# Grouped-query scores in a hybrid diffusion backbone: two 64-row matmuls of a key tile become two 128-row matmuls with zero-padded keys

## The diff under test

Mixer B's keys (context and own) are kept in two copies. Copy 0 holds head 0 in partitions 0 to 63 and zeros below; copy 1 holds zeros and head 1 in partitions 64 to 127. A score matmul of B then takes all 128 partitions of a copy and of the query tile; the heads come one after the other, all key tiles of head 0 first. GpSimd writes the zeros once a layer, VectorE copies each half of a key tile to its copy, and the DMA of the context keys is split in two. Mixers A and C are as before.

```diff
--- before.py
+++ after.py
@@ -55,6 +55,7 @@
 
 QOFF, KOFF, VOFF, OOFF = 0, 4096, 9216, 24192
 QBOFF, KBOFF, VBOFF = 16896, 20992, 22272
+KB1OFF = 14496
 NP = 6
 CTXW = {"A": (0, 4, 512), "B": (512, 1, 128), "C": (640, 4, 512)}
 MIXES = ("A", "B", "C")
@@ -497,6 +498,10 @@
             o = KBOFF if mix == "B" else KOFF + j * 1280
             return arena[:, o + c0: o + c1]
 
+        def KB_padded(x, c0, c1):
+            o = KB1OFF if x else KBOFF
+            return arena[:, o + c0:o + c1]
+
         def V_heads(mix, kt, n):
 
             o, w, c = {"A": (VOFF + kt * 520, 130, 128), "B": (VBOFF + kt * 132, 66, 64), "C": (VOFF + kt * 528, 66, 64)}[mix]
@@ -689,7 +694,7 @@
                     pe.wait_ge(EVD.sem, EVD.at("P", l, "C", "q", st.j, st.qp))
                     pe.wait_ge(KRD.sem, KRD.at("P", l, "C", "k", st.j, 1))
                 if st.g == 0:
-                    pe.wait_ge(s_ck[MIXES.index(mix)], 16 * (l + 1))
+                    pe.wait_ge(s_ck[MIXES.index(mix)], (32 if mix == "B" else 16) * (l + 1))
             cbias = mix == "C" and st.parts[0][0] < 8
             if cbias:
                 if st.qp == 0 and STEPS[i - 1].parts[0][0] == 9:
@@ -700,6 +705,13 @@
                     t = ECt(2 * st.j + x, u0, u0 + 128)
                     b = bass.AP(t.tensor, t.offset, [list(t.ap[0]), [128, 2], [1, 256]])
                     pe.matmul(ps[:, 2 * (i % 2) + x, :], identb[:, :], b, start=True, stop=False)
+            if mix == "B":
+                for x in range(2):
+                    for kt, q0, n, o in st.parts:
+                        mm = pe.matmul(ps[:, 2 * (i % 2) + x, o:o + n], KB_padded(x, kt * 128, (kt + 1) * 128),
+                                       QT(mix, st.j, st.qp * 512 + q0, st.qp * 512 + q0 + n), start=True, stop=True)
+                mm.then_inc(SCD.sem, SCD.done((l, i)))
+                return
             for kt, q0, n, o in st.parts:
                 stop = not cbias or o + n == 512
                 for x in range(2):
@@ -1350,7 +1362,11 @@
                     dve.tensor_tensor(out=stage_of(sn), in0=rf[:, 1, :], in1=rf[:, 3, :], op=ALU.mult).then_inc(
                         FIN.sem, FIN.done(name))
                     dve.wait_ge(FIN.sem, FIN.at(*name))
-                    dve.tensor_copy(out=KT("B", 0, c0, c1), in_=stage_of(sn)).then_inc(KRD.sem, KRD.done(name))
+                    if h == 0:
+                        dve.wait_ge(ONE.sem, ONE.at("zeros", l))
+                    dve.tensor_copy(out=KB_padded(0, c0, c1)[0:64, :], in_=stage_of(sn)[0:64, :])
+                    dve.tensor_copy(out=KB_padded(1, c0, c1)[64:128, :], in_=stage_of(sn)[64:128, :]).then_inc(
+                        KRD.sem, KRD.done(name))
 
         def dve_stream(dve, l):
             for n in range(NS + 8):
@@ -1485,9 +1501,15 @@
             elif l:
                 pool.wait_ge(MMD.sem, MMD.at("E", l - 1, 7, 1))
             o = KBOFF if mix == "B" else KOFF
-            dst = arena[:, o:o + nj * 1280].rearrange("p (j n) -> p j n", j=nj)[:, :, 1024:1280]
-            pool.dma_start(out=dst, in_=ckT_d[l, row:row + nj * 128, :].rearrange("(j p) k -> p j k", p=128)).then_inc(
-                s_ck[m], 16)
+            if mix == "B":
+                for x in range(2):
+                    p = slice(64 * x, 64 * x + 64)
+                    pool.dma_start(out=KB_padded(x, 1024, 1280)[p, :], in_=ckT_d[l, row + 64 * x:row + 64 * x + 64, :]).then_inc(
+                        s_ck[m], 16)
+            else:
+                dst = arena[:, o:o + nj * 1280].rearrange("p (j n) -> p j n", j=nj)[:, :, 1024:1280]
+                pool.dma_start(out=dst, in_=ckT_d[l, row:row + nj * 128, :].rearrange("(j p) k -> p j k", p=128)).then_inc(
+                    s_ck[m], 16)
             for t in range(2):
                 heads, c = (4, 128) if mix == "A" else (vn // 64, 64)
                 pool.dma_start(out=V_heads(mix, 8 + t, heads),
@@ -1499,6 +1521,13 @@
                 pool.wait_ge(DVS.sem, DVS.at("consts"))
             pool.tensor_copy(out=V_one(mix, 8 * a, 10 * a), in_=cones[:, 0:2 * a].unsqueeze(2)).then_inc(
                 ONE.sem, ONE.done((l, mix)))
+
+        def pool_zeros(pool, l):
+
+            pool.wait_ge(ONE.sem, ONE.at(l, "A"))
+            pool.memset(KB_padded(0, 0, 1280)[64:128, :], 0.0).then_inc(ONE.sem, ONE.done(("zero", l)))
+            pool.wait_ge(ONE.sem, ONE.at("zero", l))
+            pool.memset(KB_padded(1, 0, 1280)[0:64, :], 0.0).then_inc(ONE.sem, ONE.done(("zeros", l)))
 
         def pool_bias(pool, l, j):
 
@@ -1521,6 +1550,7 @@
                 if b[0] == "kv":
                     pool.wait_ge(MMD.sem, MMD.at("V", l, "A", 2))
                     pool_context(pool, l, "A")
+                    pool_zeros(pool, l)
                 if b == ("q", l, "B"):
                     pool_context(pool, l, "B")
                 if b == ("q", l, "C"):
```

## The computation

```python
HB, KVB, DB = 8, 2, 64            # query heads, key heads, head size
DEC_SEQ, PAST_LEN = 1024, 256     # latent keys, context keys

def blocked_attention(q, k, v):   # q (B, Sq, Hkv, G, D), k (B, Sk, Hkv, D)
    scale = D ** -0.5
    def one_block(qblk):
        s = jnp.einsum('bqhgd,bkhd->bhgqk', qblk, k, preferred_element_type=jnp.float32) * scale
        p = jax.nn.softmax(s, axis=-1).astype(v.dtype)
        return jnp.einsum('bhgqk,bkhe->bqhge', p, v)
    ...

def gqa_attention(q, k, v):
    B, Sq = q.shape[:2]
    o = blocked_attention(q.reshape(B, Sq, KVB, HB // KVB, DB), k, v)
    return o.reshape(B, Sq, OUT_B)

kb = apply_axial_rope(rmsnorm(kb, g_knorm[l]), rope)
ob = gqa_attention(qb, jnp.concatenate([kb, cache_b_k[:, l]], axis=1),
                   jnp.concatenate([vb, cache_b_v[:, l]], axis=1))
```

## The kernel as it stood

| | us |
|---|---|
| runs | 2919.9, 3221.23, 3347.3 |
| profiled execution, slowest core | 2915.3 |
| TensorE matmul busy | 2789.2 (96%) |
| TensorE weight load busy | 1367.0 (47%) |
| ScalarE busy | 1546.0 (53%) |
| VectorE busy | 1328.3 (46%) |
| GpSimd busy | 146.0 (5%) |
| score matmuls (L707), all mixers | 339.7, in 2560 matmuls |

### One profiled run, no edit

One profiled execution on the slowest core, in us unless ns is written; L12 is line 12 of the kernel. 1 busy time (PEld: TensorE's weight loads), 2 busy tenths in 40 slices (PEclk: granted clock), 3 DMA queues, 4 the chain that ended last, 5 costly groups with the idle time before them and its releaser, 6 DMA issues.

```text
span 2915.3 us, 57701 instructions; the slowest of 8 cores (2907.2 to 2915.3 us)
## 1 busy us (share of the span) xinstructions
PE 2789.2 (96%) x21024; PEld 1367.0 (47%) x21024; DVE 1328.3 (46%) x2263; ACT 1546.0 (53%) x1971; POOL 146.0 (5%) x282
## 2 busy tenths in 40 slices
PE   1899999999999999999999999999999999999998
PEld 0355544444455544444445554444444555444443
DVE  0665444532277444453146735445216654445312
ACT  1698862431279874253048897235206988625311
POOL 0000000000010000000000000000001000000000
PEclk9999999999999999999999999999999999999999
DMA  9375164444365544433447436344434751244432
GB/s 193 84 124 110 44 109 77 80 82 78 69 130 98 102 86 77 87 73 73 75 92 137 87 76 108 66 80 87 73 73 102 126 108 49 53 79 75 87 73 73
DMA packets 80748, 259.09 MB, mean 89 GB/s; under 512 B 21600, under 2 KB 30944, under 8 KB 61536
## 3 DMA queue, kind: packets, MB, share of 16 engines
q0 software_dynamic: 50912, 207.18, 41.2%
q1 hardware_dynamic: 29568, 48.23, 4.6%
HBM read 420.59 MB, written 41.94 MB: 159 GB/s over the span
## 4 chain that ended last, share of the span: by engine, by line
PE 88%; DVE 4%; issue 3%; ACT 2%; SPq 1%; DMA 1%; DVEq 0%; ACTq 0%
PE psall L886 15%; PE psall L899 15%; PE psall L832 11%; PE psall L748 9%; PE psall L707 8%; PE psall L802 7%; PE psall L842 6%; PE psall L870 4%; PE psall L642 3%; PE psall L813 2%; PE psall L702 2%; PE psall L594 1%; SPq L1541 1%; DMA xT_s<-xT 1%; PE psall L792 1%
## 5 line engine op out<-in xcount | busy, mean ns | idle before, releaser
L1012 ACT ACTIVATE pring<-psall,sm_s 128x1024 bf16<-128x1024 f32 x480 | 524.6, 1118 | 92.0 <-PE psall L707 84.9
L899 PE MATMUL psall<-arena,wring 128*128 128x512 bf16 x2048 | 452.5, 379 | 0.0
L886 PE MATMUL psall<-hT_s,wring 128*128 128x512 bf16 x2048 | 444.0, 379 | 0.0
L1009 ACT ACTIVATE pring<-psall 128x1024 bf16<-128x1024 f32 x384 | 390.4, 1024 | 50.5 <-PE psall L707 45.4
L748 PEld LDWEIGHTS psall<-arena,pring 128*128 128x128 bf16 x6912 | 346.0, 98 | 145.8 <-issue 53.2
L748 PE MATMUL psall<-arena,pring 128*128 128x65 bf16 (+1 forms) x6912 | 407.6, 203 | 6.9 <-DVE raw L1254 3.0
L832 PE MATMUL psall<-hT_s,wring 128*128 128x512 bf16 x1536 | 362.8, 379 | 0.0
L934 ACT ACTIVATE sqb<-xT_s 128x512 bf16<-128x512 f32 x144 | 89.8, 626 | 498.7 <-DVE xT_s L1401 443.7
L707 PE MATMUL psall<-arena 64*128 64x256 bf16 (+1 forms) x2560 | 339.7, 314 | 11.5 <-ACT pring L1009 6.4
L1068 ACT ACTIVATE rf<-psall,sm_s 128x512 f32<-128x512 f32 x192 | 131.9, 687 | 356.8 <-PE psall L832 356.7
L886 PEld LDWEIGHTS psall<-hT_s,wring 128*128 128x128 bf16 x2048 | 200.4, 98 | 241.8 <-issue 1.3
(11 more groups left out here) (108 smaller groups left out, 2336.6 us busy)
## 6 DMA issues: line engine op xcount, KB each, us to landing
wring<-w_ff POOLq DMA_DIRECT2D x64, 1024.0 KB, 8.0
wring<-w_mod POOLq DMA_DIRECT2D x48, 1024.0 KB, 13.3
wring<-w_gb POOLq DMA_DIRECT2D x48, 768.0 KB, 6.8
wring<-w_qkv POOLq DMA_DIRECT2D x28, 1024.0 KB, 8.9
nv<-stage SPq DMA_DIRECT2D x72, 256.0 KB, 2.4
nkT<-stage SPq DMA_DIRECT2D x72, 256.0 KB, 2.2
wring<-w_o POOLq DMA_DIRECT2D x8, 1024.0 KB, 7.9
nf<-rbx POOLq DMA_DIRECT2D x16, 448.0 KB, 14.0
```

The lines of the kernel that those rows point to most:

```text
L886: mm = pe.matmul(bank(("F", l, j, h)), wv[:, k, j % 4 * 128:(j % 4 + 1) * 128], hT[:, k, h * 512:(h + 1) * 512], start=k == 0, stop=k == 7)
L899: mm = pe.matmul(bank(("E", l, c, h)), wv[:, j, :], arena[:, j * 1024 + h * 512:j * 1024 + (h + 1) * 512], start=j == 0, stop=j == 31)
L1009: act.activation(out=pring[:, i % NP, :, :], in_=ps[:, 2 * (i % 2):2 * (i % 2) + 2, :], func=AF.Exp, scale=0.125).then_inc(EXP.sem, EXP.do ...
L1012: act.activation(out=pring[:, i % NP, :, :], in_=ps[:, 2 * (i % 2):2 * (i % 2) + 2, :], func=AF.Exp, bias=smc("mb", st.col), scale=0.125). ...
```

## On the chip

The edit hardly moved the run time (+0.22%).

The change makes the kernel a little slower: 2923.52 us median of 20 runs against 2917.55 us of 20 runs before, ratio 1.0022 with a 95% interval of 1.0014 to 1.0029. That is about 6 us. It lies inside the predicted range of 2902 to 2938 us, but no change was forecast, and this one is clear of noise.

The account below looks back on a forecast made before the run. TensorE was taken to pace mixer B's steps, ScalarE just behind; a step stays 0.43 + 0.25 + 0.43 = 1.11 us, with 2 us allowed for the rest. Forecast 2919 us beside an undisturbed 2919.9 us, range 2902 to 2938 us.

Parts of the forecast that it names:

- The exchange of overlap for gaps: Mixer B's score steps: losing the overlap adds 0.11 us, losing the gap behind the scores takes 0.11 us away.
- None stands ahead of TensorE's work for long; I allow 2 us: Extra key copies in 8 key tiles, two GpSimd memsets a layer, one split DMA: hardly delay TensorE, 2 us allowed.
- A step is 1.11 us, as before: Mixer B's steps on TensorE: projection, values and scores sum to 0.43 + 0.25 + 0.43 = 1.11 us, unchanged.
- Where ScalarE sets the pace nothing is seen: Mixer B's steps paced by ScalarE's exponential (1.025 or 1.116 us): the changed score form has no visible effect.

## Review

### Why the prediction missed its side

The prediction said that a B step costs TensorE the same in both forms, that the rest of the change (a second VectorE copy per key tile, zeros, a split DMA) is off the path and worth at most 2 us, and so that nothing would change (2919 us). The kernel came out slower by a ratio of 1.0022 (2923.52 us against 2917.55 us). Each layer has 216 attention steps, counted here from 0: the first 80 are mixer A's, the next 80 B's, the last 56 C's. What single runs say of a stretch of them is read from one profiled execution each, as the mean of its cores.

**Main cause.** The profiled execution of the changed kernel has 7.8 us more in its stretches, and 6.4 us of them lie in two parts of nearly equal size, neither of which is TensorE's regular step. First, VectorE's second copy of mixer B's key tiles, which is done during mixer A's steps. A's 320 steps took 3.1 us longer in the changed kernel, and with this second copy alone, on the kernel before, the time ratio was 1.0011 (1.0002 to 1.0021). Second, the 128-row scores. B's 320 steps took 3.3 us longer in the changed kernel and also with the 128-row scores alone, and 0.2 us longer with the copies and 64-row scores. The time ratio with these scores alone, 1.0009 (0.9998 to 1.0019), does not exclude 1, so this part rests on the traces, where with these scores alone B's stretch in layer 3 went from 96.6 to 97.4 us on each of the 8 cores. With only GpSimd's zeros, the wait for them and the split DMA the ratio was 0.999 (0.9968 to 1.0012).

**The exchange of overlap for gaps: right.** Two 64-row matmuls of 512 columns ran side by side in 0.32 us; in turn they need 0.43 us. The projection pieces around them went from 0.54 to 0.43 us in the chain, and the step stayed at 1.11 us. The gap belongs to the change of form: turns behind scores took 0.33 us behind 64-row and 0.22 us behind 128-row scores, and a group of eight values matmuls led the scores behind it by 0.35 us with 64-row and by 0.25 us with 128-row scores (step 159 of layer 1, core 7). The Trainium skill, page "TensorEngine Tiling (Array Packing)", section "Key Properties", says that a change of tiling mode drains the engine. The trace agrees: about 0.1 us at each change.

**"None stands ahead of TensorE's work for long; I allow 2 us": the step that failed first.** The prediction priced the second copy by its number (8 in the whole kernel) and took it to stand in nobody's way. But both key tiles of a layer are written just ahead of VectorE's reads of a finished unit of mixer A, and TensorE holds the next unit's values until these reads are done. In layer 1, TensorE's wait there was 0.16 us before, 0.78 us with the whole change and 0.71 us with the second copy alone. Step 15 of each layer was late by 0.62 us with the whole change, 0.62 us with the copies and 64-row scores, 0.55 us with the second copy alone, 0.07 us with the zeros and the wait alone, and 0.00 us with the 128-row scores alone. Four layers make 2.5 us of that one place, which is more than the 2 us allowed for everything. The second key tile does the same at step 25: 0.4 us in layers 0 and 2 in each of the three kernels with a second copy, and 0.0 us in the two without. In layers 1 and 3 the kernels without it move there by up to 0.3 us themselves, so its share is not known. Splitting a copy by partitions halves nothing: 128 partitions took 0.43 us, each half 0.42 us. The Trainium skill, page "VectorE: DVE Perf Modes", section "Why `tensor_reduce` can't reduce along partition axis", says that each partition lane is a pipeline of its own along the free dimension; by it the halves should cost as much as the whole, and the trace agrees.

**"A step is 1.11 us, as before", and "Where ScalarE sets the pace nothing is seen": the second failure.** The first held to 0.01 us, and only for steps that TensorE paces; the second did not hold. Four things were left out, read from the starts of the exponentials in layer 1, where the loss in B is 0.9 us:

- TensorE's exchange is not quite even. With ScalarE's load halved, every step was a little longer with 128-row scores: 0.003 us where it has two matmuls of 512 columns and 0.006 us where it has four of 256. Over steps 118 to 158 that made 0.18 us, and over a layer's 80 steps it makes 0.3 us (an estimate from these rows).
- ScalarE waits for the second head. A pair of heads ends 0.59 us after its start, not 0.39 us, and the exponential starts 0.74 us after it, not 0.54 us, although TensorE goes on as before: the cost lies ahead of the signal, and the gap given back lies partly behind it. Where ScalarE sets the pace this is a loss of up to 0.2 us, as the scores two steps later wait for that exponential. Ahead of step 125 ScalarE stood idle for 0.24 us, waiting for its scores, where it had run four exponentials without a break before. With half of ScalarE's work taken out of B's steps, this jump was gone, and the 128-row scores cost 0.62 us a layer instead of 0.90 us (layers 1 to 3), so 0.3 us a layer is shown to hang on ScalarE's load.
- A jump of 0.2 us between steps 100 and 105 stayed at half load. Two steps there (98 and 100) have no projection piece between scores and values. In both half-load kernels the scores of step 100 start 0.36 us behind the end of the exponential of two steps before, which is longer than the 0.14 us at step 124. So that they wait for it, in the same loop, is not shown, and the cause of this jump stays open.
- At B's two ends about 0.1 us a layer is left over. The 0.2 us of the later signal shows once, at step 83 (in all layers, and at half load at step 82), and 0.1 us of it comes back at step 160, mixer C's first, whose scores have 64 rows again.

**What stays open.** The traces show 7.8 us more in the stretches (8.0 us with what lies ahead of them) for the mean core, the timed runs 6.0 us. 0.35 us in the third layer's output projection and 1.0 us at the very end were in the changed kernel and in the one with its copies and 64-row scores. None of the three kernels with only one buffer of keys had the first, and they had 0.2 us or less at the end. No run tells what makes these two. Also, A's stretch differs by up to 1 us in layers 0 and 3 between executions, so A's 3.1 us is known to about 1 us; the jump at step 15, the same in all layers, is the firm part of it. B's sum has the same spread (0.8 us longer in the kernel with the zeros alone).

### What to carry to other kernels

Price an added instruction by what waits behind it at its place in the engine's order, not by the engine's busy share: a copy of 0.42 us on an engine that is 46% busy cost 0.55 us a layer at one place, as it stood ahead of a PSUM read that TensorE needed. When two overlapped matmuls are put in turn, add up two sums: the engine's time, which may come out even, and the time to the signal that the consumer waits for, which got 0.2 us longer here. Side by side and in turn were even here at 512 columns a head, with a change of form before and after. With fewer changes of form, or with more columns between them, the overlap should be ahead; this is worked out from the same rows, and no run here shows it.

### What the runs showed of the hardware

At a granted clock of 0.997, changing between 64-row and 128-row matmuls costs about 0.1 us each way: 0.32 us for a pair whose columns need 0.21 us side by side (half of 0.43 us), and 0.33 us for turns that take 0.22 us without it. VectorE's float32 to bfloat16 copy of 512 columns takes 0.42 us over 64 partitions and 0.43 us over 128. An exponential starts 0.54 us behind the start of a pair of 64-row matmuls of 512 columns and 0.74 us behind that of two 128-row ones.
